# Operand addresses of three matmul stages in a two-layer decoder step

### What does this kernel compute?

```python
def _layer(x, pe, conv_prev, ln1, w_in, ln_v, w_s, b_s, conv_w, w_a, w_b, w_o,
           ln2, w_q, k1, k2, u_tab, v_tab, ln3, w_pg, w_ple):
    h = _rmsnorm(x, ln1)
    z = h @ w_in
    ...
    x = x + (jax.nn.sigmoid(ga) * ya + jax.nn.sigmoid(gb) * yb) @ w_o
    x = x + _peer(_rmsnorm(x, ln2), w_q, k1, k2, u_tab, v_tab)
    x = x + jax.nn.sigmoid(_rmsnorm(x, ln3) @ w_pg) * (pe @ w_ple)
    return x, v, conv_new

def _peer(h, w_q, k1, k2, u_tab, v_tab):
    ...
        ue = u_tab[eid]
        a = jax.nn.gelu(jnp.einsum('thkd,td->thk', ue, xb).astype(jnp.float32))
        ve = v_tab[eid]
        return jnp.einsum('thk,thkd->td', (g * a).astype(xb.dtype), ve)
```

### Which lines change?

The 256-column operands of the first expert stage (`prompt_hi`, `prompt_lo`) and the operands of the last one (`mixed_hi`, `mixed_lo`) get other starting columns inside the same buffers `h_hi` and `h_lo`, and different ones for the two layers. The last stage has four addresses per layer and part, so eight over the two layers where it had four. The rows of `b_hi` and `b_lo` become 296 columns (1,184 bytes) long, of which 288 are used, where they were 288 (1,152 bytes). In layer 0 the order of the matmuls with the weights' lower part becomes 0 to 7.

```diff
-PAIRED = [0, 2, 1, 3, 4, 6, 5, 7]
+LOWER_ORDER = [[0, 1, 2, 3, 4, 5, 6, 7], [0, 2, 1, 3, 4, 6, 5, 7]]
...
-        b_hi = sb("b_hi", [P, C, T], F32R, front)
-        b_lo = sb("b_lo", [P, C, T], F32R, front)
+        b_hi = sb("b_hi", [P, C, T + 8], F32R, front)[:, :, 0:T]
+        b_lo = sb("b_lo", [P, C, T + 8], F32R, front)[:, :, 0:T]
...
-        def spaced(tensor, at, stride, n):
+        def placed(tensor, starts):
 
             rows = tensor[:, :, :].rearrange("p c t -> p (c t)")
-            return [rows[:, at + k * stride:at + k * stride + SEQ] for k in range(n)]
-
-        prompt_hi = [spaced(h_hi, 0, 288, C), spaced(h_hi, 0, 288, C)]
-        prompt_lo = [spaced(h_lo, 0, 288, C), spaced(h_lo, 0, 288, C)]
-        mixed_hi = [spaced(h_hi, 0, 256, 4), spaced(h_hi, 0, 256, 4)]
-        mixed_lo = [spaced(h_lo, 0, 256, 4), spaced(h_lo, 0, 256, 4)]
+            return [rows[:, at:at + SEQ] for at in starts]
+
+        uneven = [0, 264, 528, 792, 1064, 1328, 1592, 1856]
+        even = [256 * c for c in range(C)]
+        behind = [256 * c + 32 for c in range(C)]
+        prompt_hi = [placed(h_hi, uneven), placed(h_hi, even)]
+        prompt_lo = [placed(h_lo, uneven), placed(h_lo, behind)]
+        near = [0, 260, 520, 780]
+        far = [24, 296, 560, 824]
+        mixed_hi = [placed(h_hi, near), placed(h_hi, far)]
+        mixed_lo = [placed(h_lo, near), placed(h_lo, far)]
...
-                            for c in PAIRED[0:C // 2]:
+                            for c in LOWER_ORDER[L][0:C // 2]:
...
-                            for c in PAIRED[C // 2:C]:
+                            for c in LOWER_ORDER[L][C // 2:C]:
...
-                            m = with_lower(out, j, PAIRED[c] * P, prompt_hi[L][PAIRED[c]], c == C - 1)
+                            m = with_lower(out, j, LOWER_ORDER[L][c] * P, prompt_hi[L][LOWER_ORDER[L][c]], c == C - 1)
```

### Where does the old version spend its time?

How to read it: one execution, slowest core, us unless ns; L and a number is a source line. 1 busy time by engine, 2 the same in 40 slices (tenths; PEclk the granted TensorE clock), 3 DMA queues, 4 the chain that set the end, 5 groups by cost and what they waited for, 6 DMA issues and landing times.

```text
span 2231.8 us, 49268 instructions
## 1 busy us (share of the span) xinstructions
PE 2214.2 (99%) x15808; PEld 2083.2 (93%) x15808; DVE 1704.8 (76%) x3284; ACT 1353.1 (61%) x2705; POOL 860.4 (39%) x772
## 2 busy tenths in 40 slices
PE   9999999999999999999999999999999999999998
PEld 9999999999999888888999999999999998888887
DVE  7556769975888888788874567699568888888887
ACT  6544546667777555555754545566677775555555
POOL 3100108988777112121032001099887761211111
PEclk9999999999999999999999999999999999999999
DMA  6445554555544799888555455455554448998884
GB/s 234 155 143 169 167 178 162 187 188 185 163 156 158 260 310 324 272 300 296 179 185 164 142 169 186 139 187 186 185 185 156 164 158 284 311 320 268 306 278 139
DMA packets 127141, 462.94 MB, mean 207 GB/s; under 512 B 14704, under 2 KB 14864, under 8 KB 126288
## 3 DMA queue, kind: packets, MB, share of 16 engines
q1 hardware_dynamic: 106416, 385.20, 50.1%
q0 software_dynamic: 20640, 76.68, 12.1%
HBM read 457.87 MB, written 3.95 MB: 207 GB/s over the span
## 4 chain that ended last, share of the span: by engine, by line
PE 97%; DVE 1%; ACT 1%; issue 0%; DMA 0%; POOL 0%; ACTq 0%; DVEq 0%; SPq 0%; POOLq 0%
PE ps L1472 21%; PE ps L1477 20%; PE ps L1473 20%; PE ps L1712 10%; PE ps L1714 10%; PE ps L1713 10%; PE ps L1666 1%; PE ps L1667 1%; PE ps L1625 1%; DVE w_lo L902 0%; PE ps L1588 0%; PE ps L1590 0%; PE ps L1571 0%; DVE h_lo L941 0%; PE ps L1458 0%
## 5 line engine op out<-in xcount | busy, mean ns | idle before, releaser
L401 POOL TENSOR_TENSOR w_lo<-raw,w_hi 128x512 fp32r<-128x512 f32 x508 | 644.3, 1291 | 246.8 <-ACT w_hi L511 156.6
L1472 PE MATMUL ps<-h_hi,w_hi 128*128 128x256 f32 (+1 forms) x2592 | 645.1, 288 | 1.4 <-DVE h_lo L941 0.6
L1473 PE MATMUL ps<-h_lo,w_hi 128*128 128x256 f32 (+1 forms) x2592 | 637.3, 281 | 0.0
L1472 PEld LDWEIGHTS ps<-h_hi,w_hi 128*128 128x128 f32 x2592 | 488.6, 189 | 3.3 <-DVE h_lo L941 1.4
L1473 PEld LDWEIGHTS ps<-h_lo,w_hi 128*128 128x128 f32 x2592 | 487.2, 188 | 0.2
L489 ACT ACTIVATE w_hi<-raw 128x1024 fp32r<-128x1024 f32 x334 | 352.5, 1055 | 193.5 <-PE ps L1477 186.8
L1276 DVE TENSOR_TENSOR w_lo<-raw,w_hi 128x512 fp32r<-128x512 f32 x504 | 347.6, 690 | 120.3 <-ACT w_hi L743 82.3
L902 DVE TENSOR_TENSOR w_lo<-raw,w_hi 128x1024 fp32r<-128x1024 f32 x208 | 257.5, 1238 | 182.3 <-ACT w_hi L489 181.2
L1712 PE MATMUL ps<-w_hi,h_hi 128*128 128x512 f32 x1016 | 395.5, 389 | 0.0
L1713 PE MATMUL ps<-w_lo,h_hi 128*128 128x512 f32 x1016 | 395.5, 389 | 0.0
L1714 PE MATMUL ps<-w_hi,h_lo 128*128 128x512 f32 x1016 | 395.5, 389 | 0.0
(11 more groups left out here) (231 smaller groups left out, 2963.8 us busy)
## 6 DMA issues: line engine op xcount, KB each, us to landing
raw<-stream SPq DMA_DIRECT2D x730, 512.0 KB, 3.4
bias<-bias_in POOLq DMA_DIRECT2D x2, 1152.0 KB, 6.7
x_keep<-x POOLq DMA_DIRECT2D x2, 1152.0 KB, 6.0
x<-x_keep POOLq DMA_DIRECT2D x2, 1152.0 KB, 9.5
x<-x_in SPq DMA_DIRECT2D x4, 288.0 KB, 4.6
y_out<-t_op SPq DMA_DIRECT2D x4, 288.0 KB, 2.1
ws<-ws_in POOLq DMA_DIRECT2D x2, 512.0 KB, 4.1
ring<-u_rows,rows POOLq DMA_INDIRECT x44, 7.5
```

The source lines that it names most:

```text
L401: return pool.tensor_tensor(w_lo[:, k % 2, lo_col:hi_col], raw[:, k, lo_col:hi_col], w_hi[:, k % 2, lo_col:hi_col].bitcast(F32), ALU.subtract)
L1472: pe.matmul(out, wh, rhs_hi, start=first, stop=False)
L1473: pe.matmul(out, wh, rhs_lo, start=False, stop=False)
```

### What were the times without the change?

| | before |
|---|---|
| time, median of 2 runs | 2234.89 us (2234.27 to 2235.51) |
| the profiled execution's own time | 2233.51 us |
| its span | 2231.8 us |
| TensorE matmuls busy | 2214.2 us (99%) |
| TensorE weight loads busy | 2083.2 us (93%) |
| VectorE busy | 1704.8 us (76%) |
| ScalarE busy | 1353.1 us (61%) |
| GpSimd busy | 860.4 us (39%) |
| TensorE in the chain that ended last | 97% |
| granted TensorE clock | 0.999 |

### What was predicted before the run?

TensorE was taken to bound the kernel, busy 2,214.2 of 2,231.8 us; gains of 7 us (activation buffer rows), 6 us (last stage) and 6 us (first stage), 19 us in all, gave 2,216 us, range 2,178 to 2,240.

### Did it help?

The edit cost 1.2% of the run time.

| | before | after |
|---|---|---|
| time, median of 2 runs | 2234.89 us | 2260.77 us (2259.91 to 2261.64) |
| ratio to before, 95% interval | | 1.0116 (1.01 to 1.0132) |
| profiled execution's span | 2231.8 us | 2258.2 us |
| TensorE matmuls busy | 2214.2 us | 2239.3 us |
| TensorE in the chain that ended last | 97% | 97% |

A forecast was written before the change was run, and what follows sets the result against it.

The forecast's parts named there:

- TensorE bounds the kernel and that only the pitch could change: Whole kernel: TensorE busy 2,214.2 of 2,231.8 us; the change only moves read addresses, so only the pitch between matmuls can alter.
- the reading that the pitch is even at different offsets: Matmul pitch: even although operands begin at different offsets, which speaks for a largely fixed part per instruction, about 10 ns.
- The gain of 2 ns a matmul in the last stage: Last expert stage, 3,072 matmuls: new addresses win 2 ns each, 6 us.
- a pitch of 225.7 ns: Last expert stage: 443 matmuls in 100 us, 225.7 ns each against 213.3, an excess of 12 ns.
- The gain of 1 ns in the first stage: First expert stage, 6,144 matmuls of 256 columns: new addresses win 1 ns each, 6 us.
- The 7 us for the rows of 1,184 bytes: Second activation buffer, 3,456 matmuls of 288 columns: its new rows win 2 ns each, 7 us.
- The rival that the forecast named: Present regular rows already good, new ones collide with weight loads: 1 ns more on 12,672 matmuls, about 2,248 us; no own chance.

### Why was the prediction wrong?

Forecast were 19 us fewer, 2,216 us; measured were 25.9 us more, 2260.77, outside the range. The main cause is that the new addresses of the two expert stages put TensorE's two reads into a worse relation to each other. Each matmul runs while the next one's operand is loaded: in the trace the load starts together with the matmul before it. With the operands at 0 or 16 bytes from each other, modulo 256, a 512-column matmul followed the last in 226.7 ns; at most other distances in about 233 (229 to 230 at 176 and 192 bytes), on a core where nothing else ran. The last expert stages had distance 0 everywhere before and have 0, 16, 32 and 48 bytes in layer 0 and 96, 160, 192 and 224 in layer 1 now. They cost 14.6 us more, and with their addresses alone put back the kernel took 2245.84 us. The first expert stages cost 11.1 us more; there activations move past loaded weights. With the rows and the order of before put back in layer 0, and weights and activations both 32 bytes further in memory, this stage took 390.4 us as before; with the same rows 32 bytes off the weights, in layer 1, it took 395.3. So here too the relation of the two counts. How much each distance costs in this stage's sequence was not taken apart.

- That TensorE bounds the kernel and that only the pitch could change was right. The traces show the same instructions and bytes, a full clock, and 26.4 us more span, all but 0.6 us of them in the pitch of the two expert stages.
- The step that failed was the reading that the pitch is even at different offsets, and so largely a fixed part of each instruction, with addresses worth 1 or 2 ns that new ones would win back. In the last stage of the kernel before every loaded row began at a multiple of 512 bytes from the weights, so all offsets were in truth one place, and their even pitch said nothing about others. In the first stage the rows lay at 0 and 128 bytes in turn, and the pitch there was not even: by position it ran from 112 to 120 ns, in a pattern that repeats every four matmuls of the upper part (119, 112, 117, 118). Timeline rows rounded to 10 ns nearly hid it. The trace held one more hint: the first unit of each layer's last stage loads its columns from another buffer, and its matmuls, all but the very first, lasted 395 ns in the mean for 389 in the rest. No run moved that buffer, so that its place is the reason is not shown.
- The gain of 2 ns a matmul in the last stage was a loss of 3.7 ns in layer 0 and 5.8 in layer 1. The forecast read a pitch of 225.7 ns out of a count that included matmuls already under way; by the starts it was 226.7, 13.4 ns above the 213.3 that 512 columns take at 2.4 GHz. That excess did not shrink at any distance tried, so nothing was found there to win over the addresses of before.
- The gain of 1 ns in the first stage was a loss of 1.8 ns (11.1 us over 6,144 matmuls). Layer 0 lost 5.4 us: 1.3 through the plain order of the lower parts, 4.1 through the uneven rows. Layer 1 lost 5.8: rows of 256 columns cost 9.3, and the 128 bytes between upper and lower part gave 3.6 back.
- The 7 us for the rows of 1,184 bytes did not come. Alone they gave 2235.3 us, a ratio of 1.0003. That term was a guess from an excess over another shape, and no row connected it to addresses.
- The rival that the forecast named, that regular rows are the good case and new ones collide with the weight loads, was what happened in kind. It was priced at 1 ns a matmul and 2,248 us; it was 2.8 ns on the 9,216 matmuls of the two expert stages and nothing on the rest.

The Trainium skill, in the page "SBUF — State Buffer", section "Who interferes with whom", gives TensorE two independent read ports, one for the moving operand and one for the weight load, and says that it waits for nobody. The part about others agrees with the traces here: at 32 bytes a matmul took 233.3 ns on the busy core and 232.9 with the rest of it idle. That the two reads are independent does not agree: 226.7 against 233 ns by their distance alone, on the idle core, and here the measurement decides. By the page's statement the change would have made no difference in time.

What stays open is the mechanism under it. Shifting both operands alike leaves the settled pitch as it was, and a distance of 256 bytes is as good as 0, so the two reads seem to share something that repeats every 256 bytes; that is argued, not shown. Nor is the pitch a function of the distance alone: at 192 bytes a matmul took 229.2 ns in a row of equal ones and 233.3 in a kernel with all units of a layer there, where weight halves and column tiles alternate. And 288 columns moving from the second activation buffer took the same time with rows at two places modulo 256 as with rows at eight.

### What carries over to other kernels?

Where a matmul-bound kernel has no idle time left, look at the pitch from start to start by position in the loop, in single ns if the trace has them: a difference between positions that do the same work points to addresses. Keep the loaded and the moving operand at the same place modulo 256 bytes as the case to beat where 512 columns move; for 256 columns measure the real sequence, since alternating places (rows of 1,152 bytes) were better than equal ones by 3 ns. A block of matmuls ahead of the kernel, on buffers filled with ones, measures a table of such places in one run; but a set goes into the kernel only after a run of its own stage, as the order of what is read counts as well.

### What did the runs show of the hardware that was not expected?

- The pitch of 512-column matmuls depended on the distance of loaded and moving operand modulo 256 bytes: 226.7 to 227.5 ns at 0, 16 and 240 bytes, 229.2 and 229.6 at 192 and 176, 231.7 to 233.8 at all others.
- It is a relation, not an alignment: with both operands 32 bytes further the pitch was 226.7 ns once it had settled, with one of them 233.3.
- A change of distance left traces for some matmuls: after the loaded row went from 48 bytes back to 0 in layer 0 of the kernel after, the next four pitches were 236, 228, 233 and 231 ns in the mean before 227 came back. The first time round this did not happen: that unit kept 226.7 ns throughout.
- Matmuls with 256 moving columns reacted otherwise: held at one distance they took 119.6 ns at 0 bytes and 113.3 at 112 (starts 170.67 and 173.39 us, 24 matmuls), so the best place for one shape is not the best for another. No kernel with a place at 112 bytes was run.
